# A two-block kernel on one core: the order of the first modulation products, the first weight halves and the first norm's affine is changed

## The edit

All eight units of modulations are loaded and multiplied in one row; the first two dense slots, which were loaded and halved among the last units, come behind them. All eight affine pieces go to ScalarE, VectorE's first low half stands ahead of the activations' halves and its second one behind them. The loads of the remaining parameters and of the second row c, and that row's silu, are issued later. The tanh of the second row uses another tile.

```diff
@@ tiles
-        junk1, st1, CBT = al(2048), al(4), al(2048)
+        junk1, st1, CBT = al(2048), al(4), al(1024)
@@ order of loads
         for n in range(8):
-            if n > 5:
-                want_dense("in1", n - 6)
             want_vad(n)
-        for i in range(2, len(PLAN["in1"])):
+        for i in range(len(PLAN["in1"])):
             want_dense("in1", i)
             if i > 1:
                 want_vad(UNITS_IN1[i - 2])
@@ VectorE, silu_row
-                stt(cb, CBT[:, 1024 * b:1024 * b + 1024], 1.0, cb, ALU.add, ALU.mult).then_inc(*sig("v cb"))
+                stt(cb, (mods if b else CBT)[:, 0:1024], 1.0, cb, ALU.add, ALU.mult).then_inc(*sig("v cb"))
@@ VectorE
-            for _ in vads([3, 4, 5]):
-                pass
-            low("in1", 0)
-            for _ in vads([6]):
-                pass
-            low("in1", 1)
-            for _ in vads([7]):
+            for _ in vads([3, 4, 5, 6, 7]):
                 pass
             w.wait_ge(*loaded("c1"))
             shift_bias("ba1", mc, 0)
             affine("nx", mc, 0, 0, PR("gpm"), affs[:, 0:16])
-            w.wait_ge(*at("a nx h", 6))
-            chain()
-            for k in range(1, 8, 2):
-                c = slice(256 * k, 256 * k + 256)
-                ts(hT[:, c], hT[:, c], affs[:, k:k + 1], affs[:, 8 + k:9 + k], ALU.mult, ALU.add).then_inc(*sig("v nx aff", k))
+            low("in1", 0)
             for j in range(4):
-                w.wait_ge(*at("a nx aff", 2 * j))
+                w.wait_ge(*at("a nx aff", 2 * j + 1))
                 halves("in1", j, rnd(HH1)[:, 512 * j:512 * j + 512], pieces(hT, 512 * j))
+
+            low("in1", 1)
 
             for n in range(len(PLAN["in1"])):
                 low("in1", n + 2)
-                if n == 1:
+                if n == 5:
                     silu_row(1)
@@ ScalarE
+            top_half("in1", 0)
+            w.wait_ge(*at("v nx affine"))
+            chain()
+            for k in range(8):
+                c = slice(256 * k, 256 * k + 256)
+                act(hT[:, c], hT[:, c], ACT.Identity, scale=affs[:, k:k + 1], bias=affs[:, 8 + k:9 + k]).then_inc(*sig("a nx aff", k))
+            top_half("in1", 1)
             load("par", PT[:, 64:NPAR], D["params"][:, 64:NPAR])
             load("c2r", CB[:, 1024:2048], row("c2r"))
-            top_half("in1", 0)
-            top_half("in1", 1)
-            w.wait_ge(*at("v nx affine"))
-            chain()
-            for k in range(0, 8, 2):
-                c = slice(256 * k, 256 * k + 256)
-                act(hT[:, c], hT[:, c], ACT.Identity, scale=affs[:, k:k + 1], bias=affs[:, 8 + k:9 + k]).then_inc(*sig("a nx aff", k))
-            w.wait_ge(*loaded("c2r"))
-            act(CBT[:, 1024:2048], CB[:, 1024:2048], ACT.Tanh, scale=0.5).then_inc(*sig("a cb th", 1))
 
             for n in range(len(PLAN["in1"])):
                 top_half("in1", n + 2)
+                if n == 4:
+                    w.wait_ge(*loaded("c2r"))
+                    act(mods[:, 0:1024], CB[:, 1024:2048], ACT.Tanh, scale=0.5).then_inc(*sig("a cb th", 1))
```

## The program it belongs to

```python
c_act = jax.nn.silu(c)
mod = (c_act @ w_ada[l] + b_ada[l])[:, None, :]
sh_m, sc_m, ga_m, sh_f, sc_f, ga_f = jnp.split(mod, 6, axis=-1)
h = _rms_norm(x, g_pre_mix[l]) * (1.0 + sc_m) + sh_m
y = _hybrid_mixer(h, ...)          # begins with proj = h @ w_in
...
# then the first block's feed-forward, a second block with linear attention,
# and 16 experts whose weights fill the second half of the time
```

## Baseline

| | |
|---|---|
| median of 3 runs | 1389.52 us (1388.03 to 1398.24) |
| the profiled execution | 1398.37 us, span 1396.4 us, mean granted clock 0.859 |
| busy share PE / VectorE / ScalarE | 73% / 38% / 21% |
| DMA, HBM read | 413.26 MB, mean 297 GB/s over the span |
| chain that ended last | PE 41%, DMA 39%, DVE 14%, ACT 4% |

### Profiler output for the unedited kernel

The page is one execution under the profiler, slowest core; times in us unless marked ns, Lnnn a source line. Parts: engine busy times, 40 slices in busy tenths (PEclk is TensorE's granted clock), DMA queues, the critical chain, the costliest instruction groups (busy, mean ns, idle before and its releaser), DMA issues.

```text
span 1396.4 us, 12873 instructions
## 1 busy us (share of the span) xinstructions
PE 1013.8 (73%) x5366; PEld 582.4 (42%) x5366; DVE 529.5 (38%) x983; ACT 289.3 (21%) x457; POOL 28.7 (2%) x42
## 2 busy tenths in 40 slices
PE   1787888799879998899986855665555555555674
PEld 0676767686566786677764211111100111111120
DVE  6976666775543498577665100000000000000002
ACT  3322343552331333551321000000000000000000
POOL 0010000100000001000000000000000000000000
PEclk9997789999999999899996988667877877778687
DMA  9895211576434468232266999999999999999994
GB/s 390 321 369 224 91 65 59 218 284 268 174 118 151 151 248 337 76 129 103 102 251 272 421 429 431 430 432 430 430 429 432 430 429 431 430 432 430 429 432 182
DMA packets 41001, 415.13 MB, mean 297 GB/s; under 512 B 4912, under 2 KB 4912, under 8 KB 7792
## 3 DMA queue, kind: packets, MB, share of 16 engines
q1 hardware_dynamic: 38160, 405.75, 71.1%
q10 hardware_dynamic: 2784, 8.57, 1.7%
HBM read 413.26 MB, written 1.05 MB: 297 GB/s over the span
## 4 chain that ended last, share of the span: by engine, by line
PE 41%; DMA 39%; DVE 14%; ACT 4%; issue 2%; POOL 1%; DVEq 0%; POOLq 0%; ACTq 0%
DMA ring<-in_w_egu 12%; DMA ring<-in_w_ed 10%; DMA arena<-in_w_ed 7%; DMA arena<-in_w_egu 7%; PE PS L633 7%; PE PS L634 7%; PE PS L635 7%; PE PS L1234 4%; PE PS L932 3%; DVE ringR L1434 3%; PE PS L555 2%; PE PS L1296 2%; DVE arena L1311 2%; DMA ring<-in_w_in 1%; ACT ringR L2328 1%
## 5 line engine op out<-in xcount | busy, mean ns | idle before, releaser
L1234 PE MATMUL PS<-ring,arena 128*32 128x512 f32 (+1 forms) x1152 | 173.6, 738 | 107.7 <-DMA ring<-in_w_egu 107.7
L633 PE MATMUL PS<-ringR,arenaR 128*128 128x512 f32 (+1 forms) x520 | 217.4, 418 | 31.6 <-DVE arenaR L1422 24.1
L634 PE MATMUL PS<-ringR,arenaR 128*128 128x512 f32 (+1 forms) x520 | 209.8, 403 | 0.0
L635 PE MATMUL PS<-ringR,arenaR 128*128 128x512 f32 (+1 forms) x520 | 209.4, 403 | 0.0
L1434 DVE TENSOR_TENSOR ringR<-ring,ringR 128x2048 fp32r<-128x2048 f32 (+1 forms) x66 | 148.7, 2255 | 108.9 <-ACT ringR L2328 103.9
L1311 DVE SCALAR_TENSOR_TENSOR arena<-arena,PS 128x256 f32<-128x256 f32 (+2 forms) x68 | 33.3, 498 | 376.3 <-ACT arena L2745 366.5
L2328 ACT ACTIVATE ringR<-ring 128x2048 fp32r<-128x2048 f32 (+1 forms) x66 | 123.8, 1884 | 90.9 <-PE PS L635 61.5
L1234 PEld LDWEIGHTS PS<-ring,arena 128*32 128x32 f32 x1152 | 36.2, 129 | 235.4 <-DMA ring<-in_w_egu 171.2
L1296 PE MATMUL PS<-ring,arena 128*32 128x512 f32 x512 | 88.1, 823 | 53.4 <-DMA ring<-in_w_ed 52.8
L633 PEld LDWEIGHTS PS<-ringR,arenaR 128*128 128x128 f32 x520 | 101.2, 195 | 60.0 <-DVE arenaR L1422 31.0
L555 PE MATMUL PS<-CT,arena 128*128 128x128 f32 (+1 forms) x352 | 65.5, 336 | 79.5 <-DVE arena L1311 27.9
(11 more groups left out here) (328 smaller groups left out, 866.3 us busy)
## 6 DMA issues: line engine op xcount, KB each, us to landing
ring<-in_w_egu SPq DMA_DIRECT2D x48, 2048.0 KB, 35.6
ring<-in_w_ed SPq DMA_DIRECT2D x32, 2048.0 KB, 34.4
ring<-in_w_vad SPq DMA_DIRECT2D x40, 1024.0 KB, 6.9
ring<-in_w_egu SPq DMA_DIRECT2D x24, 1536.0 KB, 30.0
arena<-in_w_egu SPq DMA_DIRECT2D x16, 2048.0 KB, 35.6
arena<-in_w_ed SPq DMA_DIRECT2D x12, 2048.0 KB, 32.5
ring<-in_w_in SPq DMA_DIRECT2D x22, 1024.0 KB, 4.8
ring<-in_w_gu SPq DMA_DIRECT2D x22, 1024.0 KB, 4.8
```

What stands on the lines that cost most here:

```text
L633: mm(o, xh(k, t), hi[:, c], start=k == 0, stop=False)
L634: mm(o, xh(k, t), s.viewr[:, c], start=False, stop=False)
L635: i = mm(o, xl(k, t), hi[:, c], start=False, stop=k == nk - 1)
L1234: i = mm(PS[32 * ee:32 * ee + 32, b + a_, 0:fw], XEv[:, k, grp, 32 * ee:32 * ee + 32], wv[:, ee, a_, :], start=k == 0, stop=k == 7, tile_p ...
```

## Measured

The kernel needs nearly the same time, 0.43% less.

| | before | after |
|---|---|---|
| median of 20 runs | 1397.09 us (1388.03 to 1410.72) | 1390.12 us (1388.27 to 1394.75) |
| ratio after to before | | 0.9957, 95% interval 0.9947 to 0.9967 |
| the profiled execution's span | 1396.4 us | 1387.6 us |
| first weight matmul of in1 | 43.20 us | 36.73 us |
| VectorE's last copy of in1's output starts | 100.81 us | 95.07 us |

The kernel became 0.43% faster by the ratio, which is taken over fast runs alone (the run of 1410.72 us counts as slow); of 1397.09 us it makes 6.0 us, its interval 4.6 to 7.4 us. The two medians lie 7.0 us apart. The three runs before the prediction had a median of 1389.52 us; two of them are the two fastest of the twenty. The fastest run before, 1388.03 us, is no slower than the fastest after, 1388.27 us: the gain is one of the usual run, not of the best one.

What follows compares the result with a forecast made beforehand. VectorE's chain was taken to set the order in the first 43 us, with PE starting 6.7 us sooner and later stages following: 1389.5 - 6.7 = 1382.8 us, predicted as 1383 us, range 1377 to 1389.

Steps and rivals of the forecast that it cites:

- the level: Whole kernel's time before the change, taken as 1389.5 us, from which the gain was subtracted.
- the step at the start: First 43 us, up to in1's first weight matmul: PE starts near 36.5 us, 6.7 us sooner.
- The size of the gain: Whole kernel: nearly all of the 6.7 us won at the start reaches the end, 0.5%.
- the sum: Chain from row products, first slot, copy, affine and halves to the first weight matmul: PE starts near 36.5 us.
- the first slot: First dense slot in in1, now the ninth large load instead of the seventh: arrives near 31 us.
- the ten products: VectorE's row products of units 3 to 7: from 20.50 us at one per 1.15 us, ending near 32.0 us.
- the in1 stage: PE busy without a gap from its first weight matmul, so in1 ends as much sooner as it starts: 6.7 us.
- Passing the start on to the end: Stages after in1, expert loads included: each starts from the one before, so nearly all 6.7 us reaches the end.
- The way to the other side: In1: late dense slots make PE lose the 6.7 us in waits; a lower clock later adds 2 us: about 1392 us.

## Afterwards

### Why the level was wrong and the step at the start nearly right

**What made it faster.** The time fell by 6.0 us by the ratio, and nearly all of that was won in the first 43 us: at the end of in1 the changed kernel led by 5.74 us. The first weight matmul starts at 36.73 instead of 43.20 us, because VectorE's row products of the eight units now run without a break and the affine behind them begins at 33.03 instead of 40.34 us. Before, two low halves of 2.29 us each and a wait of 2.46 us for the second slot's high half stood among the products, as this row of the kernel before shows:

```profile
35.16 2.29 DVE L1434 TENSOR_TENSOR ringR<-ring,ringR 128x2048 fp32r<-128x2048 f32 x1 [2.46 <-ACT ringR L2328]
```

With only this order put back the first matmul came at 40.54 us, with only the two late loads (the remaining parameters and the second row c) moved forward at 39.14 us, with only the affine split between two engines again at 38.60 us. So at the first matmul the order carries the largest part, 3.8 us of the 6.5; the loads make 2.4 and ScalarE's affine 1.9 us, of which 0.2 and 0.4 us were there before these edits act, as those two traces ran later from the row products on. Even so the parts sum to more than 6.5, since each part alone runs into what the others leave: the new order by itself, with early loads and split affine, brought only 2.4 us, as its first slot then came at 33.6 instead of 31.0 us and held the low half back. In the run times only the order's part stands clear: with the order put back the ratio to the kernel before is 0.9979, with the loads early 0.9966 and with the affine split 0.9960, and the intervals of the last two overlap the 0.9957 of the whole change.

**The step that failed: the level.** The prediction subtracted 6.7 us from 1389.5 us, the median of three runs. Over 20 runs the same kernel has a median of 1397.09 us; only two lie under 1390, and they were among those three. The third run, 1398.24 us, and the profiled execution, 1398.37 us, had told that 1389.5 was not safe. 1397.09 - 6.7 would have been 1390.4 us; 1390.12 was measured, above the upper end of the range, 1389. The failed term is thus the 1389.5, which measured 7.6 us more. What let two of the twenty runs be over 7 us faster than the median stays open.

**The size of the gain.** 6.7 us was forecast and the ratio of 0.9957 makes 6.0 us, with an interval of 4.6 to 7.4; the medians differ by 7.0. Up to the first matmul the sum came out: forecast 36.5 us, measured 36.73; the first slot was forecast near 31 us and came at 31.0; the ten products were to end near 32.0 and ended at 31.9. What the prediction lacked, when it took the in1 stage to end as much sooner as it starts, was TensorE's clock. At the end of in1 the changed kernel was ahead by 5.74 us, 0.73 us less than at the first matmul. Before, nine of in1's first matmuls lasted longer than 0.45 us; after, thirteen did. Four more at 0.43 instead of 0.23 us from one to the next make 0.8 us. The granted clock of the changed kernel was 0.50, the level of 1.2 GHz, from 30 to 42 us in this profile, behind TensorE's wait of 12.06 us. For the kernel before, the clock column reads 1.00 all through this stretch, although its first matmuls stand as far apart, so there the spacing is what tells:

```profile
30.00:36.00 6.00, 0.00 (x0) 0.00 (x0) 5.25 (x10) 4.88 (x8) 0.00 (x0) 0.50 1.02 433
36.00:40.00 4.00, 3.27 (x8) 2.63 (x9) 3.59 (x7) 4.00 (x5) 0.00 (x0) 0.50 1.00 423
40.00:42.00 2.00, 2.00 (x7) 1.52 (x6) 2.00 (x2) 0.67 (x1) 0.00 (x0) 0.50 1.00 419
42.00:44.00 2.00, 2.00 (x10) 1.65 (x9) 2.00 (x2) 0.00 (x0) 0.00 (x0) 0.94 1.02 426
```

(Columns: window and its length, busy PE, PEld, DVE, ACT, POOL, granted clock, DMA share, GB/s.) How many such matmuls there are is not a constant that the change sets: in the five other kernels tried, whose in1 matmuls are the same, there were 7, 8, 8, 11 and 14. The Trainium skill, page "TensorE: Matmul & The Clock Gate", Part 1, says that the number of matmuls at the lower level varies from run to run of the same kernel. The counts here, from one profile of each kernel, fit that; they do not show it for one and the same kernel.

**Passing the start on to the end**, one to one, was right within what these runs can tell. With 24 more VectorE operations ahead of the affine the first matmul moved by 17.23 us and the time by 17.6 us by the ratios (13 to 22 us by the ends of their intervals). Against the kernel before that kernel was 10.09 us behind at the end of in1 and 10.03 us behind at the last copy of the expert stage. From VectorE's copy of the router's choice to that last copy the kernels before, after and with the delay took 626.9, 626.5 and 626.8 us, so the stage that loads at about 430 GB/s absorbed nothing of the start; in the other four profiles it took 624.1 to 627.1 us. What two profiles differ by beyond the start arose ahead of it: the changed kernel's lead over the kernel before was 5.74 us at the end of in1, 8.47 us at the router and 8.85 us at the last copy.

**The way to the other side**, dense slots coming late and PE waiting for them, did not occur: PE was busy for all of 78 to 85 us at a DMA share of 1.00, as before, and none of its waits in the in1 stage was for a load. Lateness counts at the first slot, as the kernel with the two loads moved forward shows: 2.4 us later there, 2.4 us later at the first matmul. The Trainium skill, page "DMA: Bandwidth & Descriptors", section "Queues, rings and completion order", says that each DMA engine takes turns between the queues that have work. The trace agrees: 1.4 MB on ScalarE's queue, issued from 24.9 us on, moved the landing of the slot's load, issued on SyncE's queue at 13.5 us, from 31.0 to 33.4 us.

### What to carry to other kernels

Before summing, ask how far the runs of the kernel before lie apart and where the profiled one lies among them: a gain of 0.4% is smaller than the error of a median of three, so give the difference and the level each its own range. At a start that hangs on a chain through one engine, put the work that the chain needs in one row, and load in that order, small late-needed loads on other queues included; but undo each part by itself, as parts that overlap sum to more than the whole. Read a gain at the start where its stage ends, not from two spans, which differ by the clock's course as well.

### What the runs showed of the hardware beyond that

The two profiles' spans differ by 8.8 us, 3 us more than the start explains. One piece is seen in the attention, where TensorE did the same 20 matmuls (L746 and L763 before, L744 and L761 after); they begin at 188.02 and 182.50 us. First the kernel before, then the kernel after, columns as above, and then two rows of each one's timeline:

```profile
188.00:194.00 6.00, 6.00 (x22) 5.26 (x23) 3.71 (x14) 1.07 (x2) 0.00 (x0) 0.51 0.00 0
...
188.02 3.65 PE L746 MATMUL PS<-arena,X 128*128 128x64 f32 x16
191.47 2.02 PE L763 MATMUL PS<-arena 128*128 128x256 f32 x4
```

```profile
182.64:186.30 3.66, 3.66 (x26) 2.80 (x30) 3.21 (x13) 0.95 (x2) 0.00 (x0) 1.00 0.15 60
...
182.50 1.98 PE L744 MATMUL PS<-arena,X 128*128 128x64 f32 x16
184.31 1.08 PE L761 MATMUL PS<-arena 128*128 128x256 f32 x4
```

At 0.51 they took 3.65 and 2.02 us, at 1.00 1.98 and 1.08 us. The changed kernel's lead is 5.52 us where they begin and 8.05 us at the matmul behind them (193.28 against 185.23 us), so they make 2.5 of the 3 us. The change does not touch them. Of the other kernels, those with the order put back and with the affine split ran the 16 in 1.98 us, those with the early loads, the new order alone and the delay in 3.65 us; whether a kernel's start decides this or chance does is not shown. The kernel with the new order alone lost far more in its profile: it was 2.61 us ahead of the kernel before at the end of in1 and 5.03 us behind where a later group of matmuls (L567 before, L565 there) begins, at 145.53 and 150.56 us, and its granted clock from 130 to 150 us was 0.50, where the kernel before had 0.88 and 0.66. The new order alone:

```profile
130.00:140.00 10.00, 8.53 (x40) 7.66 (x39) 4.80 (x16) 2.16 (x4) 0.00 (x0) 0.50 0.39 154
140.00:150.00 10.00, 10.00 (x42) 8.70 (x42) 2.90 (x11) 0.39 (x1) 0.00 (x0) 0.50 0.01 2
```

The kernel before:

```profile
130.00:140.00 10.00, 8.53 (x66) 6.36 (x58) 6.91 (x27) 3.95 (x14) 0.00 (x0) 0.88 0.56 210
140.00:150.00 10.00, 10.00 (x60) 8.20 (x60) 3.66 (x15) 1.28 (x4) 0.00 (x0) 0.66 0.35 120
```

One such course of the clock outweighed the whole gain of that kernel in one execution. That the clock also makes the spread of the 20 runs is argued, not shown. The mean granted clock of a run does not tell: of 20 further runs of the kernel before, the fastest, 1389.96 us, had 0.858, the others from 0.847 to 0.865.
